# The gelu projection of block (1, 0) moved ahead of that block's gates in the recurrence of a Griffin-style encoder layer

## The chip, the cores and the metric

One core of a Trainium2 chip runs the whole program. The metric is device microseconds of one execution of the kernel, both sequences in one launch, and the median over several runs is compared. An execution that was also profiled gives the trace.

## The reference, cut to what matters

One encoder layer is applied to two sequences, of 1024 and of 512 tokens, with model width 1024. Its first part, the one that the change touches, is a bidirectional gated linear recurrence over 1280 channels; windowed attention, a mix and a gated MLP follow.

```python
proj = x @ w_in + b_in
u_lru, g_lru, q, k, v, gate_lru, gate_attn = split(proj)
u = depthwise_conv(u_lru, w_lru_conv, b_lru_conv)          # 4 taps
# per direction, 8 diagonal blocks of 160 channels:
r = sigmoid(block_diag_linear(u, w_a, b_a))
i = sigmoid(block_diag_linear(u, w_x, b_x))
log_a = 8 * r * log_sigmoid(lam)
a, bt = exp(log_a), sqrt(-expm1(2 * log_a)) * (i * u)
h = scan(a * h + bt)                                       # forward and backward
y_lru = ((h_fwd + h_bwd) * gelu(g_lru)) @ w_lru_out
```

## The kernel before

The long sequence (q = 0, T = 1024) goes through all its stages first, then the short one (q = 1, T = 512). Every matrix product is done as three products of rounded heads and tails, so one projection of 128 channels is 8 x 3 matmuls for each 512 tokens: 48 in the long sequence, 24 in the short one.

**Tiles of the recurrence.** The 1280 channels are eight blocks of 160. The first 128 channels of each block make a tile of their own, (h, jj) with half h = 0, 1 and jj = 0 to 3; the last 32 channels of the four blocks of a half are gathered into one more tile, the rest tile (h, 4), called `REST_TILE` in the code. Here u10 stands for the projection of the recurrence channels of tile (1, 0), g10 for that of its gelu branch, gates10 for the gate products of its block, and so on.

**The order.** The list `order_lru` is written out by hand. TensorE runs its entries in that order: an entry u or g is one projection (L1443), an entry gates is five groups, four gates of 128 channels (L1487) and one with the gates of the block's 32 rest channels, each closed by a product with the stacked rest rows (L1494). GpSimd (L1281 to L1292) splits the weights of entry after entry into head and tail, and in the long sequence SyncE loads the raw weights (L912, L945) and saves the split ones to DRAM (L917, L956) in the same order; the short sequence fetches the saved ones (L923, L1183). There are two weight slots in the long sequence, so an entry's weights are split only when TensorE has finished the entry two places earlier and when what the slot held has been saved.

**PSUM.** u and g entries take two bank groups in turn; the gates use banks 4 to 7, two groups of two banks in the long sequence and four single banks in the short one. TensorE may go on with gates only as ScalarE empties those banks.

**ScalarE** takes a block's four gates through the sigmoid (L2079), then the rest gates (L2087), then runs `decays` (L2042 to L2050: tanh, exp, square), and `roots` (L2056: the square root), then the gelu of a g entry (L2014) and the copy of a u entry (L2023). At the first block of the second half it also does the roots of the rest tile (0, 4), between the four sigmoids and the rest gates of gates10. There it waits for the end of gates10 on TensorE:

```python
act.wait_ge(slab_done, s0 + slab_at[("gates", h, jj)] + 3)
act.wait_ge(rest_moved[q], 64 * (blk + 1))
if h and jj == 0:
    roots(0, REST_TILE)
```

**VectorE** has a fixed order too. Around the half it does `decay_steps` of the rest tile (L2748 to L2753), the convolution of u11 (L2733), `scans` of the rest tile (L2761 the product, L2763 the scan, once for each direction; they need the roots), `split_next` (L2742, L2743: head and tail of u11, when gates10 has ended), `decay_steps` and `scans` of (1, 0), and so on. The gate buffers `sig` are few, so a sigmoid of gates11 in the long sequence waits for the scans of (1, 0) (`scan_done`).

Of the kernel before, what the change touches and what calls it, by code (L numbers as in the profile page):

```python
# [34 lines left out]
HALF = P // REST  # L35
# [206 lines left out]
def build(nc, A, out):  # L242
    ctx = ExitStack()
    with ctx:
# [53 lines left out]
        u = [place(f"u{i}", [P, TMAX]) for i in range(2)]  # L298
# [403 lines left out]
        def side_user(h, jj, T):  # L702
# [10 lines left out]
                     ("gates", 0, 1), ("g", 0, 1), ("u", 0, 3),  # L713
                     ("gates", 0, 2), ("g", 0, 2), ("u", 1, 0),
                     ("gates", 0, 3), ("u", 1, REST_TILE), ("g", 0, 3), ("u", 1, 1),
                     ("gates", 1, 0), ("g", 1, 0), ("u", 1, 2),
                     ("gates", 1, 1), ("g", 1, 1), ("u", 1, 3),
                     ("gates", 1, 2), ("g", 1, 2), ("g", 1, REST_TILE),
                     ("gates", 1, 3), ("g", 1, 3)]
# [185 lines left out]
        with nc.Block() as block:  # L905

            @block.sync
            def _(sp):
# [31 lines left out]
                for n, (kind, h, jj) in enumerate(order_lru):  # L940
                    if n in (1, 2):
                        sp.wait_ge(x_landed[2 * n - 1], 16)
                    if kind == "gates":
                        load(n, n % 2, A["w_gate"][HALF * h + jj, :, :], GATEW)
                        sp.dma_start(gs_raw[:, :], A["w_gate_rest"][HALF * h + jj, :, :]).then_inc(stack_in, 16)  # L945
                    else:
                        load(n, n % 2, A["w_" + kind][feature_tile(h, jj), :, :])
                    if kind == "gates" and jj > 1:
                        moves_of_block(0, T, h, jj - 1)
                    if kind == "gates" and jj == 1:  # L950
                        stack_second(0, T, h)
                    if n >= 2:
                        save(n - 2, n % 2, width_of[n - 2])
                        if order_lru[n - 2][0] == "gates":
                            blk = HALF * order_lru[n - 2][1] + order_lru[n - 2][2]
                            sp.dma_start(gs_dram[blk, :, :], gs[:, :].bitcast(F32)).then_inc(gs_saved, 16)  # L956
                    if kind == "gates" and jj == 1:
                        moves_of_block(0, T, h, 0)
                    if kind == "gates" and jj > 1:
                        store_y(sp, 0, T, h, jj - 2)  # L960
                    if (kind, h, jj) == ("g", 1, 0):
                        stack_rests(sp, 0, T, 1, 0)
                blk = BLOCKS - 1

# [199 lines left out]
                for n, (kind, h, jj) in enumerate(order_lru):  # L1164
                    s = first_slab(1, "lru") + n
                    if n == 3:

                        sp.wait_ge(x_split, 2 * KD)
                    if n < 4:
                        free = first_slab(0, "mlp") + 6  # L1170
                        sp.wait_ge(form_used, 7 * FAST)
                    else:
                        free = s - 4 + 3
                    fetch(free, n, slot_of(1, "lru", n), width_of[n])
                    if n == 2:
                        for left in range(STEPS - RAWS, STEPS):
                            keep_split(left)
                    if kind == "gates":
                        blk = HALF * h + jj
                        if blk:  # L1180
                            sp.wait_ge(slab_done, last_gates + 3)
                        last_gates = s
                        sp.dma_start(gs[:, :].bitcast(F32), gs_dram[blk, :, :]).then_inc(stack_in, 16)  # L1183
                        if jj == 1:
                            stack_second(1, T, h)
                        if jj:
                            moves_of_block(1, T, h, jj - 1)
                        if jj > 1:
                            store_y(sp, 1, T, h, jj - 2)
                    if (kind, h, jj) == ("g", 1, 0):  # L1190
                        stack_rests(sp, 1, T, 1, 0)
                def load_rest(i):

# [767 lines left out]
            def _(act):  # L1961
# [22 lines left out]
                for q, T in enumerate(SEQS):  # L1984
# [86 lines left out]
                    for h in range(2):  # L2071
                        for jj in range(HALF):
                            blk = HALF * h + jj
                            last = side_user(h, jj, T)
                            for place_of, m in enumerate(GATE_ORDER):
                                act.wait_ge(gate_full[q], 4 * blk + place_of + 1)
                                if last is not None:
                                    act.wait_ge(scan_done[q], 2 * last + 3 + m % 2)
                                A1(side(sig[m], jj, T), gate_psum(5 * blk + place_of, T), ACT.Sigmoid,  # L2079
                                   bias=col("b_gate", 8 * m + blk)).then_inc(gate_evac[q], 1)  # L2080
                            if blk == HALF + 1:
                                store_y(act, q, T, 0, REST_TILE)
# [4 lines that stand above are left out]
                            A1(sig_rest[:, 0:T], gate_psum(5 * blk + 4, T), ACT.Sigmoid,  # L2087
                               bias=col("b_gate_rest", blk)).then_inc(gate_evac[q], 1)

                            if jj == HALF - 1:  # L2090
                                move_rest_gates(act, q, T, h, jj)
                            if h and jj == 0:
                                store_y(act, q, T, 0, HALF - 1)
                            act.wait_ge(gate_evac[q], 5 * blk + 3 + gate_banks(T))
                            decays(h, jj, [side(r, jj, T) for r in sig[0:2]])
                            if jj == HALF - 1:
                                store_y(act, q, T, h, jj - 1)
                            if h == 0 and jj == HALF - 1:
                                take("u", 1, REST_TILE)
                            roots(h, jj)  # L2100
                            if q == 0 and blk == 1:
                                repeat_rows()
                            if jj < HALF - 1:
                                for e in behind_gates(h, jj):
                                    take(*e)
                        take("g", h, HALF - 1)
                        act.wait_ge(rest_moved[q], 64 * (HALF * h + HALF + 1))
                        decays(h, REST_TILE, [r[:, 0:T] for r in sigr[0:2]])
                        if h == 0:
                            take("u", 1, 1)  # L2110
                        else:
                            roots(1, REST_TILE)
                            store_y(act, q, T, 1, HALF - 1)
# [1469 lines left out]
```

## Time and profile before

| | us |
|---|---|
| median of 3 runs | 2637.73 (2635.17 to 2638.13) |
| the profiled execution's own time | 2636.1 |
| its span, first to last instruction | 2634.2 |
| TensorE matmul busy | 2553.7 (97%) |
| VectorE busy | 1708.4 (65%) |
| ScalarE busy | 1017.2 (39%) |
| GpSimd busy | 632.1 (24%) |

The span is divided among stages with different limits. The recurrence of the long sequence takes about the first 340 us, that of the short one lies around 1750 to 1910 us. A timeline row reads: start, duration, engine, line, operation, output and inputs, count, and in square brackets the idle time of the engine before it with what ended that.

### The profile page before, as it was taken

What the parts mean: (1) busy time and instruction counts of PE and PEld (TensorE: products, weight loads), DVE (VectorE), ACT (ScalarE), POOL (GpSimd) and SP (SyncE); (2) the same over time, 40 slices, a digit from 0 to 9 for tenths busy, and PEclk for the clock granted to TensorE, in tenths of its full rate; (3) what the DMA queues carried; (4) which work ended last, traced back from release to release, by engine and by line L of the source; (5) the groups of instructions that cost most, each with busy time, mean ns of one, the idle gap of its engine ahead of it and who ended that gap; (6) DMA issues with size and microseconds to landing.
All of it is one profiled execution on the core that took longest, in us unless ns stands there. A gap on an engine that the chain in (4) does not pass through costs nothing.

```text
span 2634.2 us, 32144 instructions
## 1 busy us (share of the span) xinstructions
PE 2553.7 (97%) x11418; PEld 2103.7 (80%) x11418; DVE 1708.4 (65%) x2275; ACT 1017.2 (39%) x1535; POOL 632.1 (24%) x402
## 2 busy tenths in 40 slices
PE   8998999999999999899999999989999999999998
PEld 6887888888778887788888878867788787888876
DVE  6889765625721557888888688677643515644486
ACT  3667623313410014534444444549822301211254
POOL 3554553364233432323232000100022200000000
PEclk9999999999999999999999999999999999999999
DMA  6655556676687763453534597766688893655477
GB/s 218 209 187 184 194 200 233 224 258 233 230 335 289 265 246 120 150 186 143 189 146 180 211 322 259 271 232 202 244 297 311 302 377 134 232 192 193 169 256 260
DMA packets 238099, 598.28 MB, mean 227 GB/s; under 512 B 20583, under 2 KB 72039, under 8 KB 235920
## 3 DMA queue, kind: packets, MB, share of 16 engines
q1 hardware_dynamic: 181344, 495.98, 53.2%
q10 hardware_dynamic: 56624, 100.59, 10.8%
q8 instruction: 79, 1.29, 0.2%
q14 instruction: 52, 0.43, 0.0%
HBM read 356.08 MB, written 231.49 MB: 223 GB/s over the span
## 4 chain that ended last, share of the span: by engine, by line
PE 79%; DVE 11%; DMA 5%; ACT 3%; issue 1%; ACTq 0%; SPq 0%; POOL 0%; DVEq 0%; POOLq 0%
PE ps L1443 34%; PE ps L1806 15%; PE ps L1624 8%; PE ps L1867 6%; PE ps L1718 5%; PE ps L1915 4%; DMA gate_in<-gate_dram 3%; PE ps L1487 2%; PE ps L1607 2%; PE ps L1657 2%; DMA w_raw<-w_down 1%; PE ps L1644 1%; DVE tau L2763 1%; PE ps L1494 1%; PE ps L1784 0%
## 5 line engine op out<-in xcount | busy, mean ns | idle before, releaser
L1443 PE MATMUL ps<-XH,W 128*128 128x512 f32 x2752 | 807.5, 392 | 22.3 <-POOL W L1282 10.4
L1443 PEld LDWEIGHTS ps<-XH,W 128*128 128x128 f32 x2752 | 518.4, 189 | 136.6 <-POOL W L1282 10.4
L1443 PE MATMUL ps<-XL,W 128*128 128x512 f32 x1376 | 482.9, 391 | 0.0
L1443 PEld LDWEIGHTS ps<-XL,W 128*128 128x128 f32 x1376 | 259.8, 189 | 54.1
L1867 PE MATMUL ps<-Wd,Hd 128*128 128x512 f32 x984 | 225.1, 390 | 3.1 <-DVE Hd L3288 3.0
L1867 PEld LDWEIGHTS ps<-Wd,Hd 128*128 128x128 f32 x984 | 184.2, 188 | 43.7 <-DVE Hd L3288 5.4
L1624 PE MATMUL ps<-XH,W 128*128 128x512 f32 x672 | 216.4, 393 | 0.0
L1282 POOL TENSOR_TENSOR W<-raw,W 128x1024 fp32r<-128x1024 f32 (+2 forms) x72 | 203.0, 2819 | 6.0
L1394 POOL TENSOR_TENSOR A<-raw,A 128x512 fp32r<-128x512 f32 x66 | 127.4, 1931 | 308.5 <-ACT A L2384 302.0
L1281 POOL TENSOR_SCALAR W<-raw 128x1024 fp32r<-128x1024 f32 (+2 forms) x72 | 88.3, 1227 | 444.8 <-PE ps L1443 185.0
L1806 PE MATMUL ps<-XH,A 128*128 128x512 f32 x528 | 169.9, 389 | 0.0
L1624 PEld LDWEIGHTS ps<-XH,W 128*128 128x128 f32 x672 | 126.2, 188 | 25.4
L1624 PE MATMUL ps<-XL,W 128*128 128x512 f32 x336 | 131.1, 390 | 0.0
L1915 PE MATMUL ps<-Ws,Hs 128*128 128x512 f32 x504 | 117.2, 392 | 2.1 <-DVE Hs L3057 2.0
L2250 ACT ACTIVATE gate_in<-gate_in 128x1024 f32<-128x1024 f32 (+1 forms) x32 | 26.9, 846 | 236.1 <-DMA gate_in<-gate_dram 236.1
L2196 ACT ACTIVATE probs<-probs,small 128x384 f32<-128x384 f32 (+1 forms) x96 | 54.5, 570 | 160.0 <-DVE small L2878 160.0
L1806 PEld LDWEIGHTS ps<-XH,A 128*128 128x128 f32 x528 | 99.1, 188 | 20.6
L1915 PEld LDWEIGHTS ps<-Ws,Hs 128*128 128x128 f32 x504 | 94.1, 188 | 25.0 <-DVE Ws L3051 4.8
L1443 PE MATMUL ps<-ATH,W 128*128 128x512 f32 x384 | 108.7, 390 | 1.4 <-DVE gate_in L2944 1.4
L1487 PE MATMUL ps<-u_head,W 128*128 128x512 f32 x240 | 84.9, 411 | 19.8 <-ACT sig L2079 10.5
L1806 PE MATMUL ps<-XL,A 128*128 128x512 f32 x264 | 102.7, 389 | 0.0
L2503 ACT ACTIVATE Wd<-w_raw 128x512 fp32r<-128x512 f32 x82 | 51.7, 630 | 119.2 <-PE ps L1867 74.2
(326 smaller groups left out, 4798.4 us busy)
## 6 DMA issues: line engine op xcount, KB each, us to landing
W<-w_split SPq DMA_DIRECT2D x106, 1024.0 KB, 5.7
w_split<-W SPq DMA_DIRECT2D x59, 1024.0 KB, 6.5
w_split<-A SPq DMA_DIRECT2D x66, 512.0 KB, 3.8
raw<-w_up SPq DMA_DIRECT2D x48, 512.0 KB, 5.7
f_dram<-Wd SPq DMA_DIRECT2D x40, 512.0 KB, 4.1
Ws<-f_dram SPq DMA_DIRECT2D x40, 512.0 KB, 5.0
w_raw<-w_down SPq DMA_DIRECT2D x64, 256.0 KB, 5.1
w_raw<-T_dram SPq DMA_DIRECT2D x64, 256.0 KB, 3.2
```

Source lines behind the costliest of these rows:

```text
L1281: order(pool.tensor_scalar(half(0, slot, 0)[:, 0:width], raw[slot][:, 0:width], 1.0, 1.0, ALU.mult, ALU.mult))
L1282: return pool.tensor_tensor(half(0, slot, 1)[:, 0:width], raw[slot][:, 0:width], half(0, slot, 0)[:, 0:width].bitcast(F32), ALU.subtract)
L1394: pool.tensor_tensor(forms[side][n][:, 1, :], weight_raw(n), forms[side][n][:, 0, :].bitcast(F32), ALU.subtract).then_inc(a_split, 1)
L1443: last = nc.tensor.matmul(bank(group, c), lhs(wl, k), rhs(xl, k, c), start=(k == 0 and n == 0), stop=(k == nk - 1 and n == 2))
L1487: nc.tensor.matmul(ps[:, first + c, :], w[wl][:, m * P:(m + 1) * P], ut[xl][:, c * CH:(c + 1) * CH], start=(i == 0), stop=False, skip_grou ...
L1607: last = nc.tensor.matmul(ps[:, hd % 2, 0:(hi - lo) * P], a[:, hd, n * P:(n + 1) * P], b[:, lo * P:hi * P], start=(i == 0), stop=(i == 2))
L1624: last = nc.tensor.matmul(ps[:, 2 + side, :], half(q, slot_of(q, "attn", slab), wl)[:, k * P:(k + 1) * P], x_rhs(xl, k, c), start=(k == 0 ...
L1718: last = nc.tensor.matmul(ps[:, 2 * pair + f, :], X[q][xl][:, k, tt * P:(tt + 1) * P], half(q, slot_of(q, "w_o", k), wl)[:, f * CH:(f + 1) ...
L1806: last = nc.tensor.matmul(ps[:, bank_no, :], forms[side][form][:, wl, k * P:(k + 1) * P], x_form(of, xl)[:, k, :], start=(start and k == 0 ...
L1867: last = nc.tensor.matmul(ps[:, BANKS_OF[PRODUCTS.index(name)] + t, :], H_down[slot][:, xl, t * P:(t + 1) * P], w_slot(s)[:, wl, :], start ...
L1915: last = nc.tensor.matmul(ps[:, short_bank(name, t), :], H_short[s % H_RING][:, xl, t * P:(t + 1) * P], W_short[s % W_RING][:, wl, :], sta ...
L2196: A1(probs[blk % 2][:, hd, 0:(hi - lo) * P], probs[blk % 2][:, hd, 0:(hi - lo) * P], ACT.Exp, bias=stat[:, 4 + hd:5 + hd], accum_out=stat[ ...
```

## The change

In `order_lru`, the entries ("gates", 1, 0) and ("g", 1, 0) change places. ScalarE's own order of work stays: the gelu of g10, which used to be taken as one of the entries behind gates10, is now called by name at the same place. The loading of the stacked rest rows for gates10 stays at the second of the two places on SyncE. Both sequences use the list.

```diff
-                     ("gates", 1, 0), ("g", 1, 0), ("u", 1, 2),
+                     ("g", 1, 0), ("gates", 1, 0), ("u", 1, 2),
...
-                    if (kind, h, jj) == ("g", 1, 0):
+                    if (kind, h, jj) == ("gates", 1, 0):
                         stack_rests(sp, 0, T, 1, 0)
...
-                    if (kind, h, jj) == ("g", 1, 0):
+                    if (kind, h, jj) == ("gates", 1, 0):
                         stack_rests(sp, 1, T, 1, 0)
...
                             roots(h, jj)
                             if q == 0 and blk == 1:
                                 repeat_rows()
+                            if blk == HALF:
+                                take("g", 1, 0)
                             if jj < HALF - 1:
                                 for e in behind_gates(h, jj):
                                     take(*e)
```

On TensorE, in the long sequence, behind the last matmuls of u11 (weights in slot W_54), there stood before the first gate group of gates10 (weights in slot W_55):

```order
L1443 MATMUL ps<-XL,W_54 128x512 x2
L1443 MATMUL ps<-XH,W_54 128x512 x2
L1487 MATMUL ps<-u_head,W_55 128x512 x2
L1487 MATMUL ps<-u_tail,W_55 128x512 x2
L1487 MATMUL ps<-u_head,W_55 128x512 x2
L1494 MATMUL ps<-u_stack,gs 128x512 x2
```

At the same place the changed kernel has the projection g10, whose 48 matmuls read slot W_55; its last ones and the start of gates10, now in W_54, are these:

```order
L1443 MATMUL ps<-XL,W_55 128x512 x2
L1443 MATMUL ps<-XH,W_55 128x512 x2
L1487 MATMUL ps<-u_head,W_54 128x512 x2
L1487 MATMUL ps<-u_tail,W_54 128x512 x2
L1487 MATMUL ps<-u_head,W_54 128x512 x2
L1494 MATMUL ps<-u_stack,gs 128x512 x2
```

Gates10 has moved back by one whole projection, and the entries in front of g10 and behind gates10 (u11, u12, gates11) stand where they stood. The short sequence shows the same exchange with 24 matmuls.

On GpSimd, in the long sequence, the splits of the two weights change places with their slots (gs is the stack of rest-channel weights):

```order
-L1281 TENSOR_SCALAR W_55<-raw_53 128x640
-L1282 TENSOR_TENSOR W_55<-raw_53,W_55 128x640
-L1291 TENSOR_SCALAR gs<-gs_raw 96x640
-L1292 TENSOR_TENSOR gs<-gs_raw,gs 32x640
-L1281 TENSOR_SCALAR W_54<-raw_52 128x1024
-L1282 TENSOR_TENSOR W_54<-raw_52,W_54 128x1024
+L1281 TENSOR_SCALAR W_55<-raw_53 128x1024
+L1282 TENSOR_TENSOR W_55<-raw_53,W_55 128x1024
+L1281 TENSOR_SCALAR W_54<-raw_52 128x640
+L1282 TENSOR_TENSOR W_54<-raw_52,W_54 128x640
+L1291 TENSOR_SCALAR gs<-gs_raw 96x640
+L1292 TENSOR_TENSOR gs<-gs_raw,gs 32x640
```

Gates10 now uses the slot that gates11 will need next, two entries later. On SyncE, behind the load of gates11's weights and the three moves of rest rows that wait for the end of gates10, there stood before the save of g10's weights (slot W_54) and then the moves of gates10's rest gates:

```order
L945 DMA gs_raw<-w_gate_rest 96x640
L883 DMA u_stack<-ur_head 32x1024
L883 DMA u_stack<-ur_tail 32x1024
L883 DMA u_stack<-ur_head 32x1024
L917 DMA w_split<-W_54 256x1x1024
L890 DMA sigr_88<-sig_rest 32x1024
```

In the changed kernel the save of gates10's weights stands there, with that of its stack:

```order
L945 DMA gs_raw<-w_gate_rest 96x640
L883 DMA u_stack<-ur_head 32x1024
L883 DMA u_stack<-ur_tail 32x1024
L883 DMA u_stack<-ur_head 32x1024
L917 DMA w_split<-W_54 256x1x640
L956 DMA gs_dram<-gs 96x640
L890 DMA sigr_88<-sig_rest 32x1024
```

The save of slot W_54, which the split of gates11's weights waits for, is behind the end of gates10 in both.

## Rows read from the trace of the kernel before

**Rows 1.** The page's chain that ended last, share of the span by engine.

```profile
PE 79%; DVE 11%; DMA 5%; ACT 3%; issue 1%; ACTq 0%; SPq 0%; POOL 0%; DVEq 0%; POOLq 0%
```

**Rows 2.** Timeline of TensorE, long sequence, gates10 to gates11.

```profile
196.32 0.61 PE L1487 MATMUL ps<-u_head,W 128*128 128x512 f32 x2
...
203.55 0.63 PE L1494 MATMUL ps<-u_stack,gs 96*128 96x512 f32 x2
...
205.88 0.63 PE L1443 MATMUL ps<-XH,W 128*128 128x512 f32 x2
...
227.66 0.62 PE L1487 MATMUL ps<-u_head,W 128*128 128x512 f32 x2
...
238.49 1.22 PE L1487 MATMUL ps<-u_head,W 128*128 128x512 f32 x2 [6.99 <-ACT sig L2079]
```

**Rows 3.** Timeline of ScalarE, the same stretch.

```profile
204.22 1.12 ACT L2079 ACTIVATE sig<-ps,cols 128x1024 f32<-128x1024 f32 x1 [0.73 <-PE ps L1494]
205.65 1.28 ACT L2056 ACT_TABLE_LOAD   x1 [0.31 <-DVE tau L2753]
206.94 1.06 ACT L2056 ACTIVATE tau<-tau 128x1024 f32<-128x1024 f32 x1
...
223.33 1.06 ACT L2050 ACTIVATE sig_rest<-sig 128x1024 f32<-128x1024 f32 x1 [5.34 <-DMA sigr<-sig_rest]
...
237.33 2.12 ACT L2079 ACTIVATE sig<-ps,cols 128x1024 f32<-128x1024 f32 x2
```

**Rows 4.** Timeline of VectorE, the same stretch.

```profile
211.91 1.23 DVE L2761 TENSOR_TENSOR sigr<-sigr,tau 128x1024 f32<-128x1024 f32 x1
...
216.76 2.29 DVE L2763 TENSOR_TENSOR_SCAN tau<-sigr,sigr 128x1024 f32<-128x1024 f32 x1
...
231.33 4.32 DVE L2763 TENSOR_TENSOR_SCAN tau<-sig,sig 128x1024 f32<-128x1024 f32 x1
...
236.94 2.29 DVE L2763 TENSOR_TENSOR_SCAN tau<-sig,sig 128x1024 f32<-128x1024 f32 x1
```

**Rows 5.** Timeline of TensorE, short sequence, in gates10 and in gates11.

```profile
1831.93 0.40 PE L1494 MATMUL ps<-u_stack,gs 96*128 96x512 f32 x1
...
1850.08 0.50 PE L1487 MATMUL ps<-u_head,W 128*128 128x512 f32 x1 [2.21 <-ACT sig L2079]
```

**Rows 6.** Timeline of ScalarE, short sequence, gates10 to gates11.

```profile
1831.08 2.42 ACT L2079 ACTIVATE sig<-ps,cols 128x512 f32<-128x512 f32 x4
...
1834.82 0.63 ACT L2056 ACTIVATE tau<-tau 128x512 f32<-128x512 f32 x1
...
1849.34 1.27 ACT L2079 ACTIVATE sig<-ps,cols 128x512 f32<-128x512 f32 x2
```

**Rows 7.** Timeline of VectorE, short sequence, the first product of the rest scans.

```profile
1835.55 0.69 DVE L2761 TENSOR_TENSOR sigr<-sigr,tau 128x512 f32<-128x512 f32 x1 [0.49 <-ACT tau L2056]
```

**Rows 8.** Timeline of SyncE's queue, long sequence: the save behind gates10.

```profile
208.80 0.60 SPq L917 DMA_DIRECT2D w_split<-W  x1
```

**Rows 9.** DMA issues from 200 to 235 us: count, KB each, us to landing.

```profile
w_split<-W SPq DMA_DIRECT2D x1, 640.0 KB, 5.2
```

**Rows 10.** Timeline of GpSimd: gates11's split, first and last, and part of g11's.

```profile
217.22 2.35 POOL L1281 TENSOR_SCALAR W<-raw 128x640 fp32r<-128x640 f32 x1 [7.00 <-PE ps L1443]
...
223.30 2.41 POOL L1292 TENSOR_TENSOR gs<-gs_raw,gs 32x640 fp32r<-32x640 f32 x1
...
230.30 3.20 POOL L1282 TENSOR_TENSOR W<-raw,W 128x1024 fp32r<-128x1024 f32 x1
```

**Rows 11.** Windows behind two TensorE waits: length, busy and (count) by engine, clock.

```profile
238.40:244.40 6.00, 5.91 (x14) 4.65 (x15) 5.79 (x7) 2.17 (x3) 0.00 (x0) 0.52 0.00 0
1756.20:1759.80 3.60, 3.48 (x9) 2.80 (x9) 2.59 (x6) 2.05 (x3) 0.00 (x0) 0.51 0.00 0
```

**Rows 12.** Timeline of TensorE, two later waits.

```profile
1103.15 0.77 PE L1806 MATMUL ps<-XH,S 128*128 128x512 f32 x1 [5.39 <-DVE lv_raw L3170]
...
1756.32 0.76 PE L1487 MATMUL ps<-u_head,W 128*128 128x512 f32 x1 [8.99 <-DVE u_tail L2743]
```

## The prediction

> **What bounds the kernel now.** The chain that ended last [rows 1] is TensorE for 79% of the span and VectorE for 11%, so a microsecond that TensorE loses costs one, unless a later wait gives it back. I then read the timelines of TensorE, ScalarE and VectorE around the half of both recurrences, for two things: where TensorE waits there, and who is late.
>
> In the long sequence TensorE goes from u11 into gates10 at 196.32 and from gates10 into g10 at 205.88 [rows 2] and shows no wait ahead of either. Its wait of 6.99 us lies two entries later, in gates11, whose first two groups start at 227.66 and whose third starts at 238.49; it is for the first sigmoid of gates11, started at 237.33 [rows 3]. That sigmoid needs the first scan of (1, 0), which VectorE ended at 231.33 + 4.32 = 235.65 [rows 4]. Backwards from there: VectorE had begun the rest tile's products at 211.91 [rows 4] and went from one instruction to the next until then, and the roots that these products need came from ScalarE at 206.94 + 1.06 = 208.00 [rows 3]. So VectorE sets the end of the wait, and ScalarE had 211.91 - 208.00 = 3.9 us in hand.
>
> In the short sequence TensorE again waits in gates11, 2.21 us, until the sigmoid that starts at 1849.34 has ended [rows 5, 6]. Here ScalarE is the late one: the first product of the rest scans waited 0.49 us for its root [rows 7].
>
> **The change, step by step.** No instruction is added or removed; the weights, their loads and saves are the same, in another order. What it does is put one projection between u11 and gates10. Two projections take 227.66 - 205.88 = 21.8 us [rows 2], so one is 10.9 us, and its 48 matmuls are 0.227 us each; in the short sequence 24 of them make 5.45 us. TensorE does the same work up to gates11, so gates11 is reached at the same time, and what moves is the end of gates10, by one projection. Everything that waits for gates10 moves with it.
>
> *Long sequence.* The fourth gate of gates10 is closed by matmuls that start at 203.55, and its sigmoid starts 0.67 us later, at 204.22 [rows 2, 3]. With 10.9 us more these are 214.4 and 215.1. The sigmoid takes 1.12, the table load 1.28, the first root 1.06 [rows 3]: the root is ready at 218.6. VectorE stands ready at 211.91 as before, for nothing ahead of that place depends on gates10. It now waits 218.6 - 211.9 = 6.7 us, and the order of its work is fixed, so it has nothing to put there. From there the stretch to the scan's end took 235.65 - 211.91 = 23.7 us; I keep that, the scan ends at 242.3 and TensorE resumes at 245.2 in place of 238.49. **Plus 6.7 us.**
>
> Bounds: the stretch holds VectorE instructions that took 4.32 us and instructions of the same shape that took 2.29 us [rows 4], so it can shrink or swell. It can't shrink below its other branch: from the end of the second rest scan (216.76 + 2.29 = 219.05, which is 7.1 us after 211.91) to the square that waits for the moved rest gates (223.33) it took 4.3 us [rows 3, 4]; then follow that square 1.06, table load 1.28, root 1.06, product 1.23, scan 2.29. So 218.6 + 7.1 + 4.3 + 6.9 = 236.9 against 235.65: at least plus 1.3. Upwards, if both rest scans cost 4.32 in place of 2.29, plus 6.7 + 4.1 = 10.8. I take 6.7, because two splits of GpSimd fall into the stretch before and, by the reckoning of the next paragraph, after.
>
> Weights are the hidden cost here. The split of gates11's weights now waits until the save of gates10's weights is through, since they share a slot. Before, the next save was issued at 208.80, 2.9 us behind gates10 [rows 2, 8]. After: gates10 ends at 216.8, the save is issued at 219.7 and lands 5.2 us later [rows 9], at 224.9. The split took 223.30 + 2.41 - 217.22 = 8.5 us [rows 10], so TensorE gets gates11 at 233.4 and not at 227.66. It is hidden, since its first group is needed only when the scan is done at 242.3; the cover is about 6 us. Gates10's own weights are split once u11 has ended at 196.3: ready at about 204.8, needed at 207.2.
>
> *Short sequence.* The fourth gate's closing matmul starts at 1831.93 [rows 5]; with 5.45 us it is 1837.4. The sigmoid can start 0.44 us behind a last matmul (0.67 less the 0.227 of the pair's first), and takes a quarter of 2.42 us or a little more [rows 6]: it ends at 1838.45. Before, the four sigmoids ended at 1831.08 + 2.42 = 1833.50, because ScalarE came to them late. The root follows as before, 1834.82 - 1833.50 = 1.3 us later, at 1839.8: plus 5.0 us. ScalarE sets the pace, so the sigmoid of gates11 comes 5.0 us later too, and TensorE's wait grows from 2.2 to 7.2 us. **Plus 5.0 us** (4.5 to 5.45, the whole projection).
>
> *The clock.* Behind the wait of 6.99 us the granted clock was 0.52 over 6.0 us, which is the lower level of 1.2 GHz for nearly all of it, and 14 matmuls went through that take 14 x 0.227 = 3.2 us at full clock: 2.8 us lost. Behind the wait of 8.99 us in the start of the short sequence the clock was 0.51, and the same reckoning gives 3.6 - 9 x 0.227 = 1.6 us [rows 11, 12]. Behind the 2.21 us of the short sequence's gates11 the first matmul took 0.50 us, where behind the 8.99 us it took 0.76 and without a wait 0.40 [rows 5, 12]: so I take the clock to have stayed up there, and nothing to have been lost. That wait becomes 7.2 us, between 6.99 and 8.99, so the new loss is about the mean of 2.8 and 1.6: **plus 2.2 us**, with 0 and 2.8 as ends. The long sequence already pays its drop; a longer wait adds nothing there.
>
> **The sum** is 6.7 + 5.0 + 2.2 = 13.9 us on the profiled execution's own 2636.1 us: 2650.0. The median of the runs, 2637.73, is 1.6 us above that execution, so the median after is 2651.6, 0.53% more. About 0.2% (5.3 us) is what a measurement of this kernel can tell from no change.
>
> **Rivals.**
> *A, the forecast*: 2651.6, its own range 2648 to 2655. Chance 0.57.
> *B, VectorE's stretch gets shorter.* The scan of 4.32 us, from 231.33, ran beside a split of GpSimd from 230.30 to 233.50; the same shape took 2.29 us at 236.94, behind that split [rows 4, 10]. If the later stretch falls more outside GpSimd's work, the long sequence pays 1.3 to 4 us in place of 6.7: 2646 to 2649. Against it: the split of gates11 slides back as well, from 217 to 225, and stays over the stretch. Chance 0.13. The Trainium skill (GPSIMD Engine Reference, section 8, Key points) says that GpSimd shares its SBUF interfaces with VectorE and that they contend on instructions with two SBUF inputs; the two scans agree with it.
> *C, gates11's weights come too late.* If the save or the split needs over 6 us more than I gave them, each further us is paid; a second save of 5.2 us ahead of it and a split 2 us longer cost 7.2 - 6 = about 1 us, twice that 14.4 - 6 = about 8 us: 2653 to 2660. For it: the queue to the split is now longer, and nothing in the trace shows it. Chance 0.12.
> *D, the projection fills a wait: faster.* If TensorE stood waiting ahead of gates10 for longer than the 10.9 us less ScalarE's 3.9 us in hand, so over 7.0 us, g10 would run in that time for nothing, and both waits in gates11 could go: 2637.7 - 7.0 - 2.2 = 2628.5. Against it: no wait at 196.32, the place in question. Chance 0.04.
> *E, later waits give it back.* The waits of 5.39 us at 1103 and of 8.99 us at 1756 [rows 12] could swallow the long sequence's 6.7 us, if what they wait for is not itself paced by TensorE: 2637.7 + 7.2 = 2644.9; if the short sequence's is swallowed too, no change. Both waits end on VectorE, which works there on TensorE's results, so I give 0.07 to the first and 0.04 to the second.
>
> **How the numbers follow.** The predicted time is that of A, 2651.6. The range takes A, B, most of C and the larger part of E's first case: 2644 to 2657, which leaves out D, E's second case, the far end of C and 0.03 for what I haven't thought of, some 0.15 in all. Faster by over 0.2% is D, 0.04; within 0.2% is E's second case and those 0.03, 0.07; slower 0.89.
>
> **What would show it.** In the profile after: VectorE idle some 6.7 us ahead of the rest tile's first product near 212 us, ended by a root of ScalarE; gates11 starting near 233, behind GpSimd; its third group near 245, still released by a sigmoid; in the short sequence a wait of about 7 us in gates11, with the clock near 0.5 behind it; and from there all later stages shifted by the sum and otherwise alike. The forecast is wrong if VectorE doesn't wait near 212 us, if the third group of gates11 starts before 241, or if the 1103 or 1756 us waits get shorter by what the half has lost.

## The result, and the profile after

| | before | after |
|---|---|---|
| median of 5 runs each, us | 2635.17 (2633.56 to 2638.13) | 2649.97 (2648.36 to 2652.27) |
| profiled execution's own time, us | 2636.1 | 2649.97 |
| its span, us | 2634.2 | 2648.1 |

The ratio is 1.0055, with a 95% interval of 1.0044 to 1.0066. The kernel is slower, by 14.8 us between the medians and by 13.9 us between the two profiled executions; 13.9 was forecast.

The timeline of TensorE in the long sequence, the fourth gate of gates10 and the first and third group of gates11, answers to [rows 2]:

```profile
213.92 0.63 PE L1494 MATMUL ps<-u_stack,gs 96*128 96x512 f32 x2
...
231.97 1.22 PE L1487 MATMUL ps<-u_head,W 128*128 128x512 f32 x2 [4.66 <-POOL gs L1292]
...
244.72 1.22 PE L1487 MATMUL ps<-u_head,W 128*128 128x512 f32 x2 [6.44 <-ACT sig L2079]
```

The timeline of ScalarE there, the fourth sigmoid of gates10, the first root and the first sigmoid of gates11, answers to [rows 3]:

```profile
214.59 1.12 ACT L2079 ACTIVATE sig<-ps,cols 128x1024 f32<-128x1024 f32 x1 [0.74 <-PE ps L1494]
...
217.01 1.06 ACT L2056 ACTIVATE tau<-tau 128x1024 f32<-128x1024 f32 x1
...
243.55 2.12 ACT L2079 ACTIVATE sig<-ps,cols 128x1024 f32<-128x1024 f32 x2
```

The timeline of VectorE there, the first rest product and the first scan of (1, 0), answers to [rows 4]:

```profile
218.18 1.23 DVE L2763 TENSOR_TENSOR sigr<-sigr,tau 128x1024 f32<-128x1024 f32 x1 [7.19 <-ACT tau L2056]
...
237.54 4.33 DVE L2765 TENSOR_TENSOR_SCAN tau<-sig,sig 128x1024 f32<-128x1024 f32 x1
```

The three are read as one chain. The fourth gate of gates10 closes at 213.92 and no longer at 203.55, the root comes at 217.01 + 1.06 = 218.07 and no longer at 208.00, and VectorE, which had no wait there, now waits 7.19 us for it. From then on nothing is quicker than before: the stretch from the first rest product to the end of the scan is 237.54 + 4.33 - 218.18 = 23.7 us, as it was, and TensorE gets its third group 6.2 us later (6.5, if counted from the first matmul of each trace, 10.45 and 10.20).

The new wait of 4.66 us ahead of gates11 costs nothing, since the groups behind it had to wait for the scan anyway. It ends on GpSimd, whose timeline answers to [rows 10]:

```profile
224.14 1.70 POOL L1281 TENSOR_SCALAR W<-raw 128x640 fp32r<-128x640 f32 x1 [13.16 <-DMA w_split<-W]
...
229.54 2.38 POOL L1292 TENSOR_TENSOR gs<-gs_raw,gs 32x640 fp32r<-32x640 f32 x1
...
236.51 3.21 POOL L1282 TENSOR_TENSOR W<-raw,W 128x1024 fp32r<-128x1024 f32 x1
```

In the short sequence, the timeline of TensorE answers to [rows 5], with the fourth gate of gates10 and two waits in gates11:

```profile
1843.22 0.40 PE L1494 MATMUL ps<-u_stack,gs 96*128 96x512 f32 x1
...
1851.61 0.47 PE L1487 MATMUL ps<-u_head,W 128*128 128x512 f32 x1 [1.60 <-issue]
...
1861.03 0.79 PE L1487 MATMUL ps<-u_head,W 128*128 128x512 f32 x1 [5.46 <-ACT sig L2079]
```

That of ScalarE, with the last sigmoid of gates10 and the first of gates11, answers to [rows 6]:

```profile
1843.65 0.69 ACT L2079 ACTIVATE sig<-ps,cols 128x512 f32<-128x512 f32 x1 [0.24 <-PE ps L1494]
...
1860.29 1.27 ACT L2079 ACTIVATE sig<-ps,cols 128x512 f32<-128x512 f32 x2
```

The timeline of VectorE, with the first rest product and the tail of u11, answers to [rows 7]:

```profile
1846.39 0.69 DVE L2763 TENSOR_TENSOR sigr<-sigr,tau 128x512 f32<-128x512 f32 x1 [5.46 <-ACT tau L2056]
...
1850.82 0.69 DVE L2745 TENSOR_TENSOR u_tail<-u,u_head 128x512 fp32r<-128x512 f32 x1
```

ScalarE, which had done the four sigmoids in one go before [rows 6], now waits for each gate, and VectorE's wait for the root grows from 0.49 to 5.46 us. The two waits of TensorE make 1.60 + 5.46 = 7.06 us, where there were 2.21.

The windows behind the two waits in gates11 answer to [rows 11]; columns as there (length, busy and count by engine, granted clock):

```profile
244.60:250.60 6.00, 5.88 (x14) 4.63 (x15) 5.79 (x7) 2.19 (x3) 0.00 (x0) 0.50 0.00 0
1860.90:1866.00 5.10, 4.97 (x13) 3.97 (x14) 4.79 (x10) 4.66 (x8) 0.00 (x0) 0.57 0.53 177
```

The long sequence pays the drop of the clock as before. The short one now pays it too: 13 matmuls in 5.10 us are 5.10 - 13 x 0.227 = 2.1 us lost.

Two later waits of TensorE, at the 1103 and 1756 us of before, answer to [rows 12]; the third row is the gelu wait that was 2.43 us long at 1895.70 before:

```profile
1108.94 0.77 PE L1806 MATMUL ps<-XH,S 128*128 128x512 f32 x1 [5.37 <-DVE lv_raw L3172]
...
1761.69 0.77 PE L1487 MATMUL ps<-u_head,W 128*128 128x512 f32 x1 [8.71 <-DVE u_tail L2745]
...
1908.12 0.50 PE L1443 MATMUL ps<-XH,W 128*128 128x512 f32 x1 [1.97 <-ACT gelu_g L2014]
```

The places of these rows sum the change up: 5.4 us later at the start of the short sequence's gates (1756.32 to 1761.69), 5.6 more by the third group of its gates11 (1850.08 to 1861.03), 1.5 more by 1908.12, and 1.4 more in the stages behind, which the change doesn't touch.

### The profile page after: what moved, and what is told of

Read it like the earlier page. It is cut to its first block, busy times and chain, and to the rows that moved or that the text cites. A ratio compares the mean times of both kernels' runs of the same rounds, so it can differ in the third digit from the quotient of the medians.

```text
span 2648.1 us, 32144 instructions
## 1 busy us (share of the span) xinstructions
PE 2560.6 (97%) x11418; PEld 2108.8 (80%) x11418; DVE 1711.4 (65%) x2275; ACT 1017.4 (38%) x1535; POOL 626.0 (24%) x402
## 4 chain that ended last, share of the span: by engine, by line
PE 80%; DVE 10%; DMA 5%; ACT 3%; issue 1%; ACTq 0%; SPq 0%; POOL 0%; DVEq 0%; POOLq 0%
PE ps L1443 35%; PE ps L1806 15%; PE ps L1624 8%; PE ps L1867 6%; PE ps L1718 5%; PE ps L1915 4%; DMA gate_in<-gate_dram 3%; PE ps L1487 3%; PE ps L1607 2%; PE ps L1657 2%; DMA w_raw<-w_down 1%; PE ps L1644 1%; PE ps L1494 1%; DVE tau L2765 1%; PE ps L1784 1%
```

## The experiments

The theory is the forecast's: what moves is the end of gates10, ScalarE's roots of the rest tile wait for it, and the kernel pays that delay less what ScalarE had in hand. All ratios are to the kernel before on the same chip, from 5 rounds.

| run | ratio to before | 95% interval |
|---|---|---|
| e1 gates10 3.6 us late, old order | 1.0001 | 0.9992 to 1.0010 |
| e2 gates10 7.3 us late, old order | 1.0010 | 1.0001 to 1.0019 |
| e3 gates10 10.9 us late, old order | 1.0031 | 1.0019 to 1.0043 |
| e4 exchange in the long sequence | 1.0024 | 1.0014 to 1.0035 |
| e5 exchange in the short sequence | 1.0025 | 1.0016 to 1.0034 |
| e6 exchange, save first | 1.0033 | 1.0021 to 1.0045 |
| e7 exchange, roots first | 1.0023 | 1.0014 to 1.0032 |
| e8 exchange, roots and save first | 1.0024 | 1.0013 to 1.0034 |
| e9 exchange, store and roots first | 1.0003 | 0.9994 to 1.0012 |
| e10 e9 in the long sequence alone | 0.9989 | 0.9980 to 0.9998 |
| e11 store and roots first, old order, long alone | 1.0007 | 0.9998 to 1.0016 |

### Doses of delay, in the old order

If only the lateness of gates10 counts, the exchange isn't needed for it: idle matmuls ahead of gates10 do the same. They write to the bank group that g10 overwrites, and add 3.6, 7.3 or 10.9 us of TensorE work, of which the wait in gates11 takes up a part.

```diff
 n = slab_at[("gates", h, jj)]
 blk = HALF * h + jj
+if q == 0 and blk == HALF:
+    group_free(pe, q, proj_at["g", 1, 0])
+    for i in range(48):
+        nc.tensor.matmul(bank(...), X[q][0][...], X[q][0][...], start=True, stop=True)
 slab_in(q, "lru", n)
```

The 48 are those of e3; e1 has 16 and e2 has 32.

> The kernel before with 16 idle matmuls (their output is overwritten) put on TensorE ahead of gates10, in the long sequence alone: gates10 ends 16 x 0.227 = 3.6 us later, the weights, slots, loads and saves keep their old order. Theory, that gates10's lateness costs what goes beyond ScalarE's 3.9 us in hand: nothing is lost, the 3.6 us come out of TensorE's wait of 6.99 us in gates11, which shrinks to about 3.4 us, and its third group still starts at about 238.5 us; total 0 (within 1 us, perhaps a little less for a shorter stretch at the low clock). Rival 1, that each us ahead of gates10 costs one: plus 3.6 us. Rival 2, that the exchange costs through the order of weights and saves and not through gates10's lateness: 0.

> The same with 32 idle matmuls, 7.3 us. Theory: 7.3 - 3.9 = plus 3.1 to 3.4 us; VectorE waits about 3 us ahead of the rest tile's first product, TensorE's third group of gates11 starts near 241.8. Rival 1: plus 7.3 us. Rival 2: TensorE's wait of 6.99 us swallows 7.0 of it, plus 0.3 us.

> The same with 48 idle matmuls, 10.9 us, as much as the projection g10 takes, with weights and saves in the old order. Theory: plus 6.5 us, what the exchange cost in the long sequence, with VectorE idle for 7.2 us ahead of the rest tile's first product; TensorE reaches gates11 at 238.6 us, has its first two groups done by 242.5 and waits little. Rival 1: plus 10.9 us. Rival 2: 10.9 - 7.0 = plus 3.9 us, since the order of weights and saves is the old one.

The timelines of VectorE and TensorE, first rest product and third group of gates11, for e1:

```profile
211.33 3.08 DVE L2767 TENSOR_TENSOR sigr<-sigr,tau 128x1024 f32<-128x1024 f32 x1
...
237.80 0.90 PE L1493 MATMUL ps<-u_head,W 128*128 128x512 f32 x2 [2.79 <-ACT sig L2085]
```

The same for e2:

```profile
214.75 3.12 DVE L2767 TENSOR_TENSOR sigr<-sigr,tau 128x1024 f32<-128x1024 f32 x1 [3.62 <-ACT tau L2062]
...
241.25 0.73 PE L1493 MATMUL ps<-u_head,W 128*128 128x512 f32 x2 [2.79 <-ACT sig L2085]
```

And for e3:

```profile
218.57 3.12 DVE L2767 TENSOR_TENSOR sigr<-sigr,tau 128x1024 f32<-128x1024 f32 x1 [7.24 <-ACT tau L2062]
...
245.06 0.73 PE L1493 MATMUL ps<-u_head,W 128*128 128x512 f32 x2 [2.78 <-ACT sig L2085]
```

With the 3.9 us in hand that the forecast read from [rows 3, 4], the doses should make VectorE wait 0, 3.4 and 7.0 us; it waited 0, 3.62 and 7.24. The third group moved by -0.7, +2.8 and +6.6 us. A response that is flat up to the slack and then goes one for one is what the theory says; a cost that grew from the first microsecond, or a delay taken up elsewhere, isn't seen. By its time alone e2 doesn't exclude its second rival, 0.3 us, but the place of its third group does. The first product takes 3.1 us in these runs, as a split of GpSimd now lies beside it, yet from its start to the third group it is 26.5 us in all three, and 26.6 before. The order of the projections, the weights and their saves are as before in these runs, so lateness alone is enough to explain the long sequence's loss. By the start of the short sequence's gates (1754.44, 1757.34 and 1760.74, against 1756.32) the shift is -1.9, +1.0 and +4.4 us, 1 to 2 us less than at the third group. About 1 us of it shows in the clock: over the 6.0 us from the third group on, the granted clock is 0.72 in all three and was 0.53 in the kernel before, and the projection behind gates11 starts 7.2 us after the third group and not 8.3. The rest can't be told from chance: e5 below has the long sequence of the kernel before, with its third group at 238.55, and still reaches the short sequence's gates at 1753.95, 2.4 us early. The middle values of the ratios are 0.3, 2.6 and 8.2 us, the last with 5 to 11 as its interval.

### Each sequence alone

Here each sequence has a list of its own, and only one list has the exchange.

```diff
+order_old = order_lru[:17] + [order_lru[18], order_lru[17]] + order_lru[19:]
+orders = [order_lru if q in new else order_old for q in range(2)]
...
-                            if blk == HALF:
+                            if blk == HALF and q in new:
                                 take("g", 1, 0)
```

For e4, `new` is (0,), and for e5 (1,).

> The exchange in the long sequence alone; the short one keeps the old order. Theory: plus 6.5 us on TensorE's third group of gates11, of which the later waits of the long sequence keep at least 5.4 us, so plus 5.4 to 6.7 us in total, and nothing at the half of the short sequence, whose wait in gates11 is 2.2 us again with the clock staying up. Rival, that the long sequence's loss is swallowed by the later waits at 1103 and 1756 us: 0 to 1 us.

> The exchange in the short sequence alone; the long one keeps the old order. Theory: ScalarE's chain through gates10 slides by 5.0 us, TensorE's wait in gates11 grows from 2.2 to some 7.2 us, and the clock behind it falls to the lower level for a while, as it did with both exchanged: plus 5.0 + 1.5 to 2.2 = 6.5 to 7.2 us in total, the long sequence as before. Rival, that the loss in the short sequence is only the wait and the clock costs nothing: plus 5.0 us.

TensorE's waits in the long sequence's gates11 in e4:

```profile
232.34 1.22 PE L1492 MATMUL ps<-u_head,W 128*128 128x512 f32 x2 [4.66 <-POOL gs L1297]
...
245.07 1.22 PE L1492 MATMUL ps<-u_head,W 128*128 128x512 f32 x2 [7.46 <-ACT sig L2084]
```

And in the short sequence's gates11 in e5:

```profile
1844.49 0.47 PE L1492 MATMUL ps<-u_head,W 128*128 128x512 f32 x1 [1.60 <-issue]
...
1853.95 0.79 PE L1492 MATMUL ps<-u_head,W 128*128 128x512 f32 x1 [5.50 <-ACT sig L2084]
```

Each half shows the waits of the full change, and each costs about 6.5 us (0.0024 and 0.0025 of 2636). Together they make 0.0049, and the full change 0.0055 with an interval from 0.0044: within the intervals the two losses add.

### The late weights and GpSimd's place

In e6, gates10's weights are saved before SyncE waits for the end of gates10, so the split of gates11's weights can begin earlier.

```diff
-                    if kind == "gates" and jj == 1:
+                    if kind == "gates" and jj == 1 and not h:
                         stack_second(0, T, h)
...
+                    if kind == "gates" and jj == 1 and h:
+                        stack_second(0, T, h)
                     if kind == "gates" and jj == 1:
                         moves_of_block(0, T, h, 0)
```

> The changed kernel, with SyncE saving gates10's weights ahead of the moves that wait for the end of gates10, so that the save no longer stands behind them. GpSimd can then split gates11's weights from the end of gates10, about 216.5 us, and TensorE gets gates11 at about 227.5 instead of 232.0 us. Theory, that the late root sets the end of the wait and the late weights are hidden: TensorE's third group of gates11 stays at 244.7 us (within 2 us, as GpSimd's work now lies beside other VectorE instructions), total the same as the change, plus 13 to 15 us to before. Rival, that the late weights cost: the 4.7 us that TensorE waits for them go, total plus 9 us.

The timelines of VectorE, GpSimd and TensorE in e6, from the first rest product on:

```profile
218.44 1.97 DVE L2765 TENSOR_TENSOR sigr<-sigr,tau 128x1024 f32<-128x1024 f32 x1 [7.19 <-ACT tau L2058]
220.45 2.69 DVE L2767 TENSOR_TENSOR_SCAN tau<-sigr,sigr 128x1024 f32<-128x1024 f32 x1
223.17 2.40 DVE L2765 TENSOR_TENSOR sigr<-sigr,tau 128x1024 f32<-128x1024 f32 x1
...
228.66 1.23 DVE L2747 TENSOR_TENSOR u_tail<-u,u_head 128x1024 fp32r<-128x1024 f32 x1
...
236.96 2.29 DVE L2767 TENSOR_TENSOR_SCAN tau<-sig,sig 128x1024 f32<-128x1024 f32 x1
...
221.08 3.41 POOL L1294 TENSOR_TENSOR gs<-gs_raw,gs 32x640 fp32r<-32x640 f32 x1
...
229.99 0.70 PE L1489 MATMUL ps<-u_head,W 128*128 128x512 f32 x2 [2.40 <-issue]
...
242.54 1.22 PE L1489 MATMUL ps<-u_head,W 128*128 128x512 f32 x2 [8.62 <-ACT sig L2081]
```

The weights come earlier, at 221.08 + 3.41 = 224.49, but gates11 begins only 2.0 us earlier than in the changed kernel, and not the 4.5 expected: it now waits for the tail of u11, which VectorE ends at 228.66 + 1.23 = 229.89. Its wait for the sigmoid is the longer for it, 8.62 us: rival C, the late weights, is not what is paid. What the third group gains, 244.72 - 242.54 = 2.2 us, comes from VectorE: its stretch from the first rest product to the end of the scan is 236.96 + 2.29 - 218.44 = 20.8 us and not 23.7. Of these 2.9 us some 0.7 are not passed on: the stretch starts 0.26 us later, and ScalarE, busy with the gelu of g10 and the copy of u12 until 240.07, takes the sigmoid later than it could. The rest products and the first rest scan now lie beside GpSimd and are slower, but the scan of (1, 0) lies clear of it and takes 2.29 us in place of 4.33. So rival B's mechanism is real, and worth some 3 us when the splits are moved; the change by itself did not move them clear of the scan. The total doesn't speak for the theory: it came at 1.0033, plus 8.7 us (5.5 to 11.9), where the theory had 13 to 15 and the rival 9. The trace tells them apart. Against the changed kernel 2.2 us are gained at the third group, 2.3 at the start of the short sequence's gates (1759.41) and 1.5 at the gelu wait (1906.63); the other 2.7 of the 4.2 us by which its span is shorter (2643.9) come behind that wait. No run touches the stages there, and from that wait to the end they take 734.5 to 740.2 us in the 13 traces of this case.

### ScalarE's roots, and the store ahead of them

If the roots are late because they stand behind gates10's sigmoids, and their own input is ready earlier, then doing them ahead of those sigmoids should remove the wait of VectorE while the new order stays. This is e7; e8 has the early save of e6 as well.

```diff
+                            if blk == HALF:
+                                roots(0, REST_TILE)
                             for place_of, m in enumerate(GATE_ORDER):
                                 act.wait_ge(gate_full[q], 4 * blk + place_of + 1)
...
-                            if h and jj == 0:
-                                roots(0, REST_TILE)
```

> The changed kernel, with ScalarE taking the two roots of the rest tile ahead of the four sigmoids of gates10 instead of behind them, in both sequences; their inputs are ready before gates10 ends. Theory, that the whole loss runs through those roots: VectorE starts the rest tile's first product at about 211 us again and doesn't wait, TensorE's third group of gates11 starts at 236 to 239 us; in the short sequence two table loads of 1.28 us less and the roots in ScalarE's wait for gates10, so the sigmoids of gates11 come about 1.5 us later than before the change and not 5; total 0 to plus 4 us to before, 10 us or more of the change's loss return. Rival, that the loss is in TensorE's and GpSimd's order and not in the roots: plus 10 to 14 us.

> Both of the last two edits on the changed kernel. Theory: once the roots are early, gates11's weights (232 us on TensorE with the late save) are the next thing in the long sequence; with the early save its first groups are done by 231.5 and the third starts at 234 to 236.5 us, 2 to 4.5 us ahead of before the change; total minus 4 to plus 2 us to before. Rival, that the save is hidden still: the same time as with the roots alone.

The timelines of VectorE, TensorE and ScalarE in e7: the first rest product, the third group of gates11 in the long sequence, the start of the short sequence's gates, and in its half the tanh of (1, 0) and the third group of gates11:

```profile
211.32 1.23 DVE L2765 TENSOR_TENSOR sigr<-sigr,tau 128x1024 f32<-128x1024 f32 x1
...
237.56 0.73 PE L1487 MATMUL ps<-u_head,W 128*128 128x512 f32 x2 [1.09 <-ACT sig L2081]
...
1751.84 0.76 PE L1487 MATMUL ps<-u_head,W 128*128 128x512 f32 x1 [8.15 <-issue]
...
1839.50 1.34 ACT L2042 ACTIVATE tau<-sig,small 128x512 f32<-128x512 f32 x2 [3.22 <-DMA y_dram<-tau]
...
1851.71 0.79 PE L1487 MATMUL ps<-u_head,W 128*128 128x512 f32 x1 [6.99 <-ACT sig L2081]
```

In the long sequence it went as expected: VectorE's wait ahead of the rest product is gone, and the short sequence's gates begin 4.5 us earlier than in the kernel before (1756.32), not 5.4 later. Of these, 0.9 us stand at the third group, and 2.0 are gained by the next projection, with the clock granted at 1.00 over the 6.0 us from the third group on; the rest is within the 2.4 us of e5. The whole kernel is still 0.23% slower, about 6 us where 0 to 4 were expected. TensorE's wait in the short sequence is still 6.99 us, now for another reason: the tanh of (1, 0) writes a buffer whose store of y ScalarE itself issues only behind the rest gates' sigmoid, and it waits 3.22 us for that store. In the long sequence the same wait is 1.92 us, in e8 too.

e8 was a miss: its third group in the long sequence came at 238.35, near that of the kernel before, and its total at 1.0024, plus 6.3 us where minus 4 to plus 2 were expected; its rival, the same time as e7, is what came. In the short sequence it has e7's late store, and its wait there is 7.07 us. In the long one the scan of (1, 0) took 4.32 us again:

```profile
231.49 4.32 DVE L2769 TENSOR_TENSOR_SCAN tau<-sig,sig 128x1024 f32<-128x1024 f32 x1
...
230.47 3.19 POOL L1284 TENSOR_TENSOR W<-raw,W 128x1024 fp32r<-128x1024 f32 x1
...
238.35 1.22 PE L1489 MATMUL ps<-u_head,W 128*128 128x512 f32 x2 [7.30 <-ACT sig L2083]
```

With gates11's weights early, GpSimd's next split (that of g11) is early too, and it fell upon the scan that it had cleared in e6. I had counted the split that I moved and not the one behind it.

The next run takes away what e7 had shown in the short sequence: ScalarE issues the store ahead of the roots. e9 does this in both sequences, and e10 in the long one alone, with the old order in the short one.

```diff
                             if blk == HALF and q in new:
+                                store_y(act, q, T, 0, HALF - 1)
                                 roots(0, REST_TILE)
...
-                            if h and jj == 0:
+                            if h and jj == 0 and q not in new:
                                 store_y(act, q, T, 0, HALF - 1)
```

> The change, with ScalarE doing the roots of the rest tile ahead of the sigmoids of gates10, and issuing the store of y of block (0, 3) ahead of those roots, in both sequences. Theory (what is left of the loss in e7_roots_first sits in the short sequence, where tanh of block (1, 0) waits 3.22 us for a store that was issued too late): TensorE's wait for the sigmoids of gates11 in the short sequence falls from 6.99 us to about 4, tanh waits for no store, and the kernel stands between 2 us under and 3 us over the kernel before. Rival (the wait in the short sequence comes from the order of the projections itself, not from the store): the wait stays near 7 us and the time near 1.0023 times the kernel before.

> The changed order, the early roots and the early store in the long sequence alone; the short sequence as in the kernel before. Theory: in e7_roots_first the short sequence's gates00 began 4.5 us earlier than in the kernel before, so this kernel is 4 to 6 us faster than the kernel before (ratio 0.9977 to 0.9985), with no wait of VectorE ahead of the scans of the rest tile, and the clock of the short sequence as before. Rival (what the long sequence gives is taken back in the stages between or in the short sequence): within 1.5 us of the kernel before.

ScalarE's tanh, and TensorE's third group of gates11 with the start of the projection behind it, in the short sequence of e9:

```profile
1836.34 1.33 ACT L2042 ACTIVATE tau<-sig,small 128x512 f32<-128x512 f32 x2
...
1848.55 0.50 PE L1487 MATMUL ps<-u_head,W 128*128 128x512 f32 x1 [3.67 <-ACT sig L2083]
...
1849.66 0.63 PE L1443 MATMUL ps<-XH,W 128*128 128x512 f32 x1
```

The tanh waits for no store and TensorE's wait fell by 3.3 us, as e7's row had priced it. The clock fell behind it all the same, only later: the first matmul took 0.50 us, but over the 3.0 us from 1849.65 on the granted clock was 0.50. The kernel as a whole can't be told from the kernel before.

The timelines of TensorE and VectorE in e10, with the start of the short sequence's gates:

```profile
211.19 1.22 DVE L2772 TENSOR_TENSOR sigr<-sigr,tau 128x1024 f32<-128x1024 f32 x1
...
229.26 0.73 PE L1492 MATMUL ps<-u_head,W 128*128 128x512 f32 x2 [1.77 <-POOL gs L1297]
...
235.80 1.09 PE L1492 MATMUL ps<-u_head,W 128*128 128x512 f32 x2 [2.55 <-ACT sig L2088]
...
1751.64 0.77 PE L1492 MATMUL ps<-u_head,W 128*128 128x512 f32 x1 [9.38 <-DVE u_tail L2754]
```

The wait within gates11 has shrunk from 6.99 to 2.55 us, with another of 1.77 us ahead of it, the third group comes 2.7 us before its time in the kernel before, and the short sequence's gates 4.7 us. The ratio is 0.9989 (0.9980 to 0.9998), about 3 us faster, where 4 to 6 were expected: the middle value fell short, and the interval takes in the lower end, but the rival's 1.5 us as well. It is the fastest of the kernels, by less than the 0.2% that I set as the bound of what can be told.

### Is it the exchange or ScalarE's order?

e11 has e10's order on ScalarE without the exchange.

> The kernel before, old order of the projections, with ScalarE's roots of the rest tile and the store of y ahead of the sigmoids of gates10 in the long sequence. If the gain of e10 comes from ScalarE's order alone, this kernel is 4 to 6 us faster than the kernel before too. Theory (it takes both): the roots' input is ready only at about 205.7, the sigmoids of gates10 wait behind it, TensorE waits some 5 to 7 us for the banks within gates10, and the kernel is 3 to 7 us slower than the kernel before.

TensorE within gates10 and at the third group of gates11, in e11:

```profile
210.46 1.22 PE L1487 MATMUL ps<-u_head,W 128*128 128x512 f32 x2 [10.15 <-ACT sig L2083]
...
243.42 0.73 PE L1487 MATMUL ps<-u_head,W 128*128 128x512 f32 x2
```

The roots' input is ready only near 205.7, so with the gates at their old place the sigmoids stand behind it and TensorE waits 10.15 us in gates10. This is more than the 5 to 7 us expected, and yet the kernel lost less by the middle value, 1.8 us where 3 to 7 were expected (1.0007, 0.9998 to 1.0016), because the wait in gates11 is gone, and the fall of the clock behind it: the third group is 4.9 us late, and with a granted clock of 1.00 over the 6.0 us from there on (0.53 in the kernel before) the short sequence's gates begin 2.9 us late, at 1759.26. So, as far as these intervals tell, neither edit gains alone. The exchange makes room for the roots ahead of the sigmoids, and e10's gain, small as it is, takes both.

## Why the prediction was right, and where not

**The path.** VectorE set the end of the wait in gates11, ScalarE had 3.9 us in hand, and the kernel pays the delay less that: the root came 218.07 - 208.00 = 10.1 us later, and the third group 6.2. e1 to e3 show the slack and the slope, e7 and e10 show that the loss goes when the roots don't wait. This was the likeliest case, A.

**Plus 6.7 in the long sequence.** The third group was forecast for 245.2 and came at 244.72. VectorE's wait was 7.19 us, not 6.7, because it stood ready at 218.18 - 7.19 = 210.99 and not at 211.91, and the root came at 218.07 and not at 218.6; of both, 0.25 us is the earlier first matmul of this trace. The rest of the first contradicts the forecast's "for nothing ahead of that place depends on gates10": GpSimd's split at 206.32 before waited for the end of gates10, and a small product of VectorE beside it (L2729, at 206.84) took 0.89 us, where it took 0.16 after. The rest of the second is that TensorE goes through gates10 in 9.24 us (206.99 to 216.23) and not in 9.56 (196.32 to 205.88). The stretch of 23.7 us, which I kept as it was, stayed so to 0.1 us; e6 and e8 show that this was no law but hung on which of GpSimd's splits fell beside the scan.

**Plus 5.0 in the short one.** TensorE's last short wait ahead of the half (1.24 us in both traces, ended at 1822.85 before and at 1828.73 after) is 5.88 us late, and the third group of gates11 10.95: the half itself cost 5.1 us, and 0.5 of the 5.6 above came up ahead of it. What the forecast had not seen is that TensorE's wait has two parts: 1.60 us stand ahead of gates11's first group. The trace calls it an issue, but the tail of u11, which gates11 reads, is ended by VectorE at 1850.82 + 0.69 = 1851.51, 0.10 us ahead of that group, as in e6 (229.89 and 229.99). VectorE makes it behind the rest scans, so it too is late with the root. It was hidden, since the sigmoid comes later still, but it was a consumer that I should have followed.

**Plus 2.2 for the clock.** By the same reckoning the windows give 2.1. Some of it came back: the gelu wait fell from 2.43 to 1.97, and between the third group and that place the kernel lost 1.5 us.

**The hidden weights.** Forecast for 233.4, they came at 231.97, because the split took 229.54 + 2.38 - 224.14 = 7.8 us and not 8.5, and began at 224.14 and not 224.9. e6 shows that they were hidden.

**The sum.** 13.9 was forecast and measured between the profiled executions, but not by the same parts: 5.4 where I had 6.7, 5.6 where I had 5.0, 1.5 for 2.2, and 1.4 at the end from no step of mine. The first is as it arrives at 1756; the 0.9 us from 6.2 to it are less than the 2.4 by which e5, with the same long sequence as the kernel before, arrives there early. The 1.4 is less than the spread of the stages behind, 734.5 to 740.2 us. So single traces tell these parts no better than to some 2 us, and that the total is the same to 0.1 us is luck; between the medians it is 14.8. E, that later waits give the loss back, did not come: the waits near 1103 and 1756 are 5.37 and 8.71 us, within 0.3 us of before.

## What to carry to other kernels

When a producer is moved back behind other work, follow every consumer of its end, not only the engine that is moved: the price is the delay less the slack of the consumer on the late engine's path, and the slack can be read from the profile as the time between its result and its first use. Then look whether that consumer's own fixed order waits for the producer without needing it: here the roots needed nothing of gates10, and once they (and the store that frees their neighbour's buffer) stood ahead of it, the same exchange cost nothing or gained a little.

## What the runs showed of the hardware

When a scan or product of VectorE begins beside a running instruction of GpSimd's splits, it loses nearly the whole time until that instruction ends. The scan of 128 x 1024 takes 2.29 us alone. In the kernel before it began at 231.33, and the split from 230.30 lasted till 233.50 [rows 4, 10]: 2.17 us together, and the scan took 2.03 us longer. After the change it began at 237.54 and the split ended at 236.51 + 3.21 = 239.72: 2.18 together, 2.04 longer. In e6 a product of 1.23 us alone began at 223.17, the split ended at 221.08 + 3.41 = 224.49: 1.32 together, 1.17 longer. The Trainium skill (SBUF — State Buffer, section Summary: rules for kernel authors) says that when VectorE's instruction has two inputs in SBUF and GpSimd's reads it too, the one that is issued second is blocked until the first has ended. For VectorE these rows agree to 0.15 us. GpSimd's side agrees as well. The last instruction of a split of gate weights is quickest in the kernel before where VectorE's convolution, with one of its inputs in PSUM, lies beside it:

```profile
50.88 1.56 POOL L1292 TENSOR_TENSOR gs<-gs_raw,gs 32x640 fp32r<-32x640 f32 x1
```

In e6 the same instruction took 3.41 us, 1.85 longer, and it began beside the rest scan, which ended 2.06 us later, at 223.14. The 2.41 us of [rows 10] are slowed too: there a product of VectorE ran from 222.66 to 224.29, 0.99 us into them, and they are 0.85 us longer than 1.56.

The clock did not follow from a wait's length alone. Over the 3.0 us from the third group of gates11 in the long sequence on, the granted clock was 0.50, the lower of the two levels (1.2 GHz of 2.4), in every trace with a wait of 6.4 us or more there. Behind shorter waits it was 0.53 in e10 (2.55 us) and 0.57 in e1 (2.79), but 0.72 in e2 (2.79 too) and 1.00 in e9 (2.62). In the short sequence the wait of 2.21 us in gates11 left it at 1.00 in the kernel before, and one of 2.23 us in e1 was followed by 0.50:

```profile
1849.29 0.80 PE L1493 MATMUL ps<-u_head,W 128*128 128x512 f32 x1 [2.23 <-ACT sig L2085]
```

Nor does the first matmul tell what follows: in e9 it took 0.50 us behind 3.67 us of waiting, as behind the 2.21 before [rows 5], and the clock fell about 1 us later.
